# Attention inside the projection's stage, a joined opening, and a final norm that sums turned rows

**Profile.** How to read it: one execution, slowest core, us unless ns; L and a number is a source line. 1 busy time by engine, 2 the same in 40 slices (tenths; PEclk the granted TensorE clock), 3 DMA queues, 4 the chain that set the end, 5 groups by cost and what they waited for, 6 DMA issues and landing times. The chain is left out here.

```text
span 1408.7 us, 21948 instructions
## 1 busy us (share of the span) xinstructions
PE 1240.6 (88%) x8829; PEld 870.8 (62%) x8829; DVE 504.6 (36%) x1136; ACT 350.5 (25%) x848; POOL 405.4 (29%) x724
## 2 busy tenths in 40 slices
PE   4799988999999999889599898899987794999997
PEld 2455865877788778635355565655775553566655
DVE  2530068555566655553411011310215424111114
ACT  2451144222222221242311111211126422111112
POOL 0100057554455533101133341000007611343411
PEclk9899989999999999999799999999988997999997
DMA  9852042766666622608579997795210077888852
GB/s 366 242 165 104 0 130 72 232 194 180 196 201 200 211 48 65 200 23 312 147 305 370 378 387 272 248 131 169 94 60 1 2 300 221 317 292 280 294 187 84
DMA packets 202581, 270.48 MB, mean 192 GB/s; under 512 B 94347, under 2 KB 155931, under 8 KB 186864
## 3 DMA queue, kind: packets, MB, share of 16 engines
q1 hardware_dynamic: 164208, 224.26, 47.3%
q0 software_dynamic: 18016, 34.34, 7.3%
q10 hardware_dynamic: 20256, 10.48, 3.7%
HBM read 302.73 MB, written 32.12 MB: 238 GB/s over the span
## 5 line engine op out<-in xcount | busy, mean ns | idle before, releaser
L2228 PE MATMUL psum<-ring,slab 128*64 128x256 f32 x896 | 187.4, 388 | 3.9 <-ACT slab L2389 2.3
L2228 PE MATMUL psum<-slab 128*64 128x256 f32 x832 | 170.2, 379 | 0.0
L2228 PEld LDWEIGHTS psum<-ring,slab 128*64 128x64 f32 x896 | 115.1, 140 | 58.7 <-issue 17.1
L2256 PE MATMUL psum<-ring,ws 128*64 128x512 f32 x224 | 97.5, 612 | 22.9 <-issue 14.4
L2228 PEld LDWEIGHTS psum<-slab 128*64 128x64 f32 x832 | 107.1, 137 | 3.6 <-issue 1.0
L2256 PE MATMUL psum<-slab,ws 128*64 128x512 f32 x208 | 90.9, 616 | 2.0 <-issue 2.0
L2439 DVE TENSOR_TENSOR ws<-ws,psum 128x256 f32<-128x256 f32 (+1 forms) x28 | 17.2, 614 | 203.5 <-PE psum L2228 190.7
L2722 POOL TENSOR_SCALAR ws<-ws 128x384 f32<-128x384 f32 x32 | 39.4, 1243 | 150.9 <-DVE ws L2792 150.9
L1269 DVE TENSOR_TENSOR ws<-psum,causal 128x512 f32<-128x512 f32 x96 | 63.6, 686 | 45.7 <-PE psum L875 44.6
L2351 POOL DMA_INDIRECT slab<-moe_w,slab x66 | 66.3, 1004 | 36.7 <-issue 18.3
L2256 PEld LDWEIGHTS psum<-ring,ws 128*64 128x64 f32 x224 | 27.6, 140 | 71.0 <-issue 71.0
(11 more groups left out here) (386 smaller groups left out, 2430.0 us busy)
## 6 DMA issues: line engine op xcount, KB each, us to landing
ring<-moe_w SPq DMA_DIRECT2D x84, 1024.0 KB
ring<-ada_w SPq DMA_DIRECT2D x46, 1024.0 KB, 9.2
ws<-inverses SPq DMA_DIRECT2D x48, 256.0 KB, 4.1
slab<-moe_w SPq DMA_DIRECT2D x12, 1024.0 KB, 9.4
ring<-na_w_qkv SPq DMA_DIRECT2D x12, 1024.0 KB
slab<-y_rows SPq DMA_DIRECT2D x12, 512.0 KB, 6.0
ring<-rwkv_w_r SPq DMA_DIRECT2D x4, 1024.0 KB
ring<-rwkv_w_k SPq DMA_DIRECT2D x4, 1024.0 KB
```

Source lines behind the costliest of these rows:

```text
L2228: last = nc.tensor.matmul(k.psum[BT * g:BT * g + BT, h_bank(s, kind), 0:DE], cols_[s % 2][:, c, BT * g:BT * g + BT], w[g][:, c, :], start= ...
L2256: last = nc.tensor.matmul(k.psum[BT * g:BT * g + BT, 5 + half, :], turned_hid[s % 2][:, P * f + BT * g:P * f + BT * g + BT], w[g][:, f, 51 ...
```

**Timings so far.**

- time, median of 3 runs: 1417.29 us
- profiled execution: its time, its span: 1410.52 us, 1408.7 us
- TensorE matmuls busy: 1240.6 us (88%)
- VectorE / ScalarE / GpSimd busy: 504.6 / 350.5 / 405.4 us
- mean granted TensorE clock: 0.948 of full speed

**Computes.**

```python
for i in range(2):
    h = rmsnorm(y, norm_mix[i]) * (1 + scale) + shift          # adaLN: silu(c) @ ada_w + ada_b
    if i == 0:
        o, state = rwkv_time_mix(h, ...)                        # h + (neighbours' mean - h) * mu, projections, scan
    else:
        q, k, v = split(h @ w_qkv)                              # 16 heads of 64
        o_ctx = softmax(q_ctx k_ctx / 8) v_ctx @ w_o
        o_lat = softmax([q_lat k_lat / 8 + bias, q_lat k_cached / 8]) [v_lat, v_cached] @ w_o
    y = y + gate * o
    y = y + gate2 * hier_moe(modulate(y, norm_ffn[i]))          # routed: gather tokens, w1, w3, silu, w2, scatter
return rmsnorm(y, final_norm), state, k_ctx, v_ctx
```

**Patch.** Four things are changed. `phase_attention` is gone: its instructions follow the QKV projection in the same block, V's last two pieces are multiplied behind the scores of chunks 0 and 1, and the cached keys are turned before V's second piece is finished. `phase_ada` and the RWKV projection share a block, and the neighbour sums of the first mix are made for chunks 0-1, 2-3 and 4-7. Side piece 5 is loaded after the first gather. Of the norms behind the experts, the one of layer 0 sums all eight chunks of squares by matmul, without pairs; the final one turns the rows first, squares them in PSUM with a running sum and keeps the turned rows for the output.

```diff
 def attention_stage(k, norm):                       # was qkv_stage
 ...
     def bank(o):
-        return k.psum[:, o % 6, :]
+        return k.psum[:, o % 6 if o < 22 else 4 + (o - 22) % 4, :]
 ...
+        project(9, 19)
+        pe.wait_ge(kc_ok, 1)
+        pe.wait_ge(q_lat, 8)
+        for c in range(2):
+            for half in range(2):
+                if c == 0:
+                    pe.wait_ge(read_out, 20 + 2 * half)
+                scores(c, half)
+            project(10 + c, 22 + 3 * c)
+        pe.wait_ge(read_out, 28)
+        for c in range(LAG, DC + LAG):
+            if c < DC:
+                scores(c, 0)
+            turn(c - LAG)
+            if c < DC:
+                scores(c, 1)
+            values(c - LAG)
 ...
+        for o in range(22):
+            take(o)
+        for c in range(DC + LAG):
+            for u in range(4):
+                if c < DC:
+                    exps(c, u)
+                if c >= LAG and u < 2:
+                    turn_out(c - LAG, u)
+            if c < 2:
+                for o in range(22 + 3 * c, 25 + 3 * c):
+                    take(o)
 ...
+            ada_vector(dve)
             for i, mu in enumerate(MU):
                 for c in range(DC):
+                    if i == 0 and c == 0:
+                        dve.wait_ge(norm.moved, 5)
+                        add_sides(0, 2)
+                        dve.wait_ge(step, 6)
+                    if i == 0 and c == 2:
+                        norm.shift_on(dve, nc.vector, (5,), norm.moved_dve)
+                        dve.wait_ge(norm.moved, 7)
+                        dve.wait_ge(norm.moved_pool, 2)
+                        add_sides(2, 4)
+                        dve.wait_ge(step, 12)
 ...
             for n in range(first + NS - 2, first + NS):
-                load_piece(k, sp, n, n)
+                load_piece(k, sp, n, first - DC)
 ...
-            router.store(sp)
 ...
     def sync(sp):
+        sp.wait_ge(gathered0, 16)
+        load_side(k, sp, layer, range(5, 6))
 ...
-        pe.wait_ge(x_added, 4)
-        for i in range(2):
-            pe.wait_ge(paired, i + 1)
-            norm.mean_of(i, squares[:, 2 * i, :])
-        for c in range(4, DC):
-            pe.wait_ge(norm.squared, c + 1)
-            norm.mean_of(c, squares[:, c, :])
         if mod_at is not None:
+            for c in range(DC):
+                pe.wait_ge(norm.squared, c + 1)
+                norm.mean_of(c, squares[:, c, :])
             norm.broadcast(pe)
         else:
+            for j, (bank, lo, hi) in enumerate(turned_parts):     # chunks 0-3, 4-6, 7
+                pe.wait_ge(x_added, 2 * hi)
+                for n in range(NT):
+                    for c in range(lo, hi):
+                        last = nc.tensor.transpose(turned_x(j, n)[:, P * (c - lo):P * (c - lo) + P], x[:, c, P * n:P * n + P], k.ident[:])
+                    last.then_inc(x_turned, 1)
 ...
+            for j in range(3):
+                for n in range(NT):
+                    act.wait_ge(x_turned, 3 * NT if j == 2 else NT * j + n + 1)
+                    if j or n:
+                        act.wait_ge(part_ok, NT * j + n)
+                    src = turned_x(j, n)
+                    nc.scalar.activation(squared[:, 0:src.shape[1]], src, ACT.Square, accum_out=sums[:, n, j:j + 1]).then_inc(part_ok, 1)
```

More of the change, by code:

```diff
@@ L494, in phase_ada @@
     squares = k.act3(S_AF)
[L496 to L527, removed]
-            for g in range(4):
[L529 to L554, removed]
@@ new lines, in tensor @@
+    def tensor(pe):
+        for c in range(DC):
+            if c < NS:
+                w = take_piece(k, pe, first + c)
+            else:
+                pe.wait_ge(k.head_in[c - NS], 16)
+                w = k.head[c - NS]
+            for g in range(4):
+                last = nc.tensor.matmul(k.psum[32 * g:32 * g + 32, 0, :], k.silu_c[:, c, 2:34], w[:, 512 * g:512 * g + 512],
+                                        start=c == 0, stop=c == DC - 1)
+            last.then_inc(multiplied, 1)
+            if c < NS:
+                k.used[first + c] = (multiplied, c + 1)
+            if c == 4:
+                norm.mean_of_total(pe, 3)
+            if c == 5:
+                norm.broadcast(pe)
+        pe.wait_ge(copied, 1)
+        for t in range(4):
+            last = nc.tensor.transpose(k.psum[:, 1, P * t:P * t + P], rows[:, P * t:P * t + P], k.ident[:])
+        last.then_inc(turned, 1)
@@ new lines, in sync, with scalar, gpsimd @@
+    def sync(sp):
+        prefetch(k, sp, first, first + DC - 2)
+    def scalar(act):
+        norm.warm_root()
+        for g in range(4):
+            nc.scalar.activation(squares[:, 2 * g:2 * g + 2, :], norm.x[:, 2 * g:2 * g + 2, :], ACT.Square).then_inc(norm.squared, 1)
+        norm.take_root(act, 1)
+        act.wait_ge(multiplied, DC)
+        nc.scalar.copy(rows, k.psum[:, 0, :]).then_inc(copied, 1)
+    def gpsimd(pool):
+        norm.shift_on(pool, nc.gpsimd, (3, 4), norm.moved_pool)
@@ new lines, in vector @@
+    def vector(dve):
+        for i, m in enumerate((4, 2)):
+            dve.wait_ge(norm.squared, 4) if i == 0 else dve.wait_ge(norm.added, 1)
+            nc.vector.tensor_tensor(squares[:, 0:m, :], squares[:, 0:m, :], squares[:, m:2 * m, :], ALU.add).then_inc(norm.added, 1)
+        dve.wait_ge(norm.added, 2)
+        nc.vector.tensor_tensor(norm.total, squares[:, 0, :], squares[:, 1, :], ALU.add).then_inc(norm.added, 1)
+        norm.invert(dve)
+        norm.scale(dve)
+        dve.wait_ge(turned, 1)
+        bias = k.vec[:, V_ADAB:V_ADAB + 16].rearrange("p (g t) -> p g t", g=4)
+        nc.vector.tensor_tensor(k.mod[:, 0:16, :].rearrange("p (g t) s -> p g t s", g=4), acc,
+                                bias.unsqueeze(3).to_broadcast([P, 4, 4, 2]), ALU.add).then_inc(added, 1)
+        dve.wait_ge(added, 1)
+        norm.gains()
+        norm.shift_on(dve, nc.vector, (6, 7), norm.moved_dve)
@@ L2155, in expert_stage, with turned_x @@
     norm = Norm(k, name, x_slab, S_Y, S_PF, v_gain, mod_at, (0, 7))
-    squares, gained, paired = k.act3(S_PF), k.act3(S_Y), k.sem(f"moe{layer}_paired")
-    names = ("gained", "gain_in", "turned", "act_out", "dve_out", "stored")
-    x_gained, gain_in, out_turned, act_out, dve_out, stored = (k.sem(f"moe{layer}_x_{n}") for n in names)
+    squares, gained = k.act3(S_PF), k.act3(S_Y)
+    names = ("gained", "gain_in", "turned", "gained_turned", "part_ok", "sums_ok", "act_out", "dve_out", "stored")
+    x_gained, gain_in, x_turned, gained_turned, part_ok, sums_ok, act_out, dve_out, stored = (
+        k.sem(f"moe{layer}_x_{n}") if mod_at is None else None for n in names)
+    sums, total, squared = k.ws[:, 6180:6189].rearrange("p (n j) -> p n j", n=NT), k.ws[:, 6190:6193], k.slab[:, S_Y, 2 * D:2 * D + 512]
+    turned_parts = [(1, 0, 4), (4, 4, 7), (7, 7, 8)]
+    def turned_x(j, n):
+        bank, lo, hi = turned_parts[j]
+        return k.psum[:, 7, P * n:P * n + P] if j == 2 else k.psum[:, bank + n, 0:P * (hi - lo)]
     gain_row, out = k.slab[:, S_PB, 0:D], k.tok3(S_PF)
@@ L2371, in gpsimd @@
         pool.wait_ge(y_out1, 16 * (LAST // 2))
[L2372 to L2378, removed]
+        if mod_at is None:
+            for c in range(4):
+                pool.wait_ge(x_added, 2 * c + 2)
+                nc.gpsimd.tensor_scalar(gained[:, c, :], x[:, c, :], norm.gain[:, c:c + 1], None, ALU.mult).then_inc(x_gained, 1)
         if mod_at is not None:
@@ L2405, in scalar @@
         norm.warm_root()
[L2406 to L2409, removed]
         if mod_at is not None:
+            for c in range(DC):
+                act.wait_ge(x_added, 2 * c + 2)
+                nc.scalar.activation(squares[:, c, :], x[:, c, :], ACT.Square).then_inc(norm.squared, 1)
+            norm.take_root(act, DC)
             norm.shift_act(act, ACT_SHIFTS)
         else:
+            for j in range(3):
[5 more added lines that the diff above has]
+                    nc.scalar.activation(squared[:, 0:src.shape[1]], src, ACT.Square, accum_out=sums[:, n, j:j + 1]).then_inc(part_ok, 1)
+            act.wait_ge(sums_ok, 1)
+            nc.scalar.activation(norm.root, total, ACT.Sqrt, bias=k.eps[:], scale=1.0 / D).then_inc(norm.rooted, 1)
             act.wait_ge(norm.inverted, 1)
             for n in range(NT):
-                act.wait_ge(out_turned, 2 * n + 1)
-                nc.scalar.mul(out[:, n, 0:512], k.psum[:, 1 + n, :], norm.inverse[:, n:n + 1]).then_inc(act_out, 1)
+                act.wait_ge(gained_turned, n + 1)
+                nc.scalar.mul(out[:, n, 0:512], turned_x(0, n), norm.inverse[:, n:n + 1]).then_inc(act_out, 1)
     def vector(dve):
@@ L2466, in vector @@
         else:
+            dve.wait_ge(part_ok, 3 * NT)
+            nc.vector.tensor_reduce(total, sums, AX.X, ALU.add).then_inc(sums_ok, 1)
+            norm.invert(dve)
             dve.wait_ge(norm.inverted, 1)
@@ L2469, in vector, with attention_stage @@
             for n in range(NT):
```

(249 more changed lines are left out.)

286 lines of the change are left out of this document (47 added, 239 removed).

**Predicted.** TensorE was taken to bound the kernel (1240.6 of 1408.7 us busy), so its idle time counts: attention 10 + end 6 + layer 0's norm 2 + opening 2 + gathers 2 = 22 us, from 1417.29 to about 1395 us, range 1386 to 1404.

**Outcome.** The kernel now needs 1.5% less time.

The changed kernel takes 1396.26 us (median; 1392.99 to 1401.9) against 1417.43 us: ratio 0.9853, 95% interval 0.982 to 0.9885, so 21.2 us less. The profiled executions lie nearer together, 1392.99 us now and 1410.52 us before; what follows accounts for that pair, whose spans differ by 1408.7 - 1390.9 = 17.8 us.

What follows compares the result with a forecast made beforehand.

Steps and rivals of the forecast that it cites:

- the block's end that was counted as gone: Attention's start: the block's end ahead of the scores was to lie under V's last two pieces, over 20 us of matmuls.
- the price of the first scores: Attention's start: the scores of the first two chunks were to stay, at about 3.4 us each.
- the size of the gathers: Gathered rows, awaited 21.8 us in both layers: losing a competing 1 MB load was counted as 1 us each.
- the condition of the opening: Opening: the 2 us go only if the receptance weights have landed when the first mixed chunk is ready.
- Attention, 10 us predicted: Attention's start, 16.8 us before: some 9 us go, 1 us more because first probabilities are ready when chunk 2 begins.
- V's last matmuls over the exponentials: Attention's start: waits for the exponentials now lie under the last two V pieces, over 20 us of matmuls.
- Final norm, 6 us predicted: The end: ScalarE squares turned rows as they arrive, nine reads of at most about 0.7 us; last outputs near 1398.5.
- Gathers, 1 us in each layer predicted: TensorE's waits for gathered rows, 21.8 us in both layers: a competing 1 MB load goes, 1 us gained each.
- Opening, 2 us predicted: TensorE's 6.9 us wait for the first mixed chunk: no block's end and fewer neighbour sums save 2 us.
- Norm of layer 0, 2 us predicted: Norm behind layer 0's experts: 48 instructions without GpSimd's pair sums end about 2 us sooner than 36 waiting for pairs.
- The slow ways that were feared: Late last expert side piece in both layers, exponentials blocking V's banks: 13 us each, about 1421 us; chance of slower 0.03.

**Why the total came out as predicted, and which of its steps did not.**

The prediction was 1395 us, from 22 us of gains in five terms; 1396.26 us was measured. The main cause of the 21 us is three cuts in TensorE's idle time: the start of attention (10.6 us in the traces, of which 1.6 are lost right behind it), the final norm (6.6 us), and the waits for gathered rows (6.9 us, of which 6.1 show in the length of their stages). That makes 21.7 us; in the two profiled executions, which differ by 17.8 us, the other stages took 3.9 us back, 3.2 of them in the scan. Put into the kernel before one at a time the three gave time ratios of 0.9952, 0.9949 (the gathers) and 0.9945 (the norms), each uncertain by about 0.0035; multiplied these make 0.9847, and the full change measured 0.9853. That the total fell within 1.3 us of the forecast is in part luck: four steps missed (the block's end that was counted as gone, the price of the first scores, the size of the gathers, the condition of the opening), and their errors cancelled.

**Attention, 10 us predicted, 10.6 measured in its stage.** With this part alone the stage from QKV to the output projection shrank by 10.5 us. The main mechanism, V's last matmuls over the exponentials, was right: with attention in the same block but behind all of V the stage shrank only by 2.7 us and TensorE waited 3.28 and 2.56 us for the exponentials. Two steps were wrong in it. The block's end ahead of the scores was counted as gone; it moved. TensorE waited 3.97 us there before and 1.46 us at attention's own end; now it waits 3.63 us at the end of the joined block, so of 5.43 us only 1.8 went. And the clock has fallen to 0.50 by the end of that wait, so the first 64 matmul records of the output projection take 22.52 us instead of 20.88, which takes 1.6 us back: 9.0 us are left, and the block's end gave next to nothing. In return two chunks' scores were priced at 3.4 us each, as they ran at a granted clock of 0.50; between V's matmuls each takes 1.8 us at 1.00.

**Final norm, 6 us predicted, 6.6 measured.** Nine squares of turned rows take 5.6 us (1376.85 to 1382.49) and the root starts 0.23 us behind the last square; before, GpSimd's pair sums queued behind its gain products, the last 30 records of mean matmuls ran at a granted clock of 0.50 (6.56 us), and the turnings followed in series. From the first residual add to the last output 7.6 us went; the last stores took 1.0 us longer.

**Gathers, 1 us in each layer predicted; undersized.** That a load in front of the row store holds up the gather was right; its size was the step that failed. TensorE's two waits fell from 9.42 and 12.34 us to 6.58 and 8.25, 6.9 us together. With only the sixth side piece of the experts' weights loaded behind the first gather they fell to 15.9 us together. The size is that of the loads. In layer 0 that piece alone, 1 MB issued ahead of the last two of the three row stores, stretched the wait for the store from 8.23 to 10.22 us. In layer 1 the piece, issued 3.2 us ahead of the last store, and behind it the final norm's gains (0.5 MB), which moved with it, stretched it from 8.56 to 12.30 us. The Trainium skill, "DMA: Bandwidth & Descriptors", section "Queues, rings and completion order", says that each DMA engine takes turns between the queues that have work, packet by packet; by that rule a load and a store from different issuers slow each other, and the trace agrees with these 2.0 and 3.7 us.

**Opening, 2 us predicted "if the receptance weights have landed"; 0.65 us measured.** They had not. Mixing was ready sooner and TensorE waited 6.3 us for the weights. With the opening joined alone it started at 43.16 us, released by the load; with 2 MB of the weights left out it started 4.61 us behind the modulation instead of 6.66, released by the mixing. The step that failed was the condition: the mixing was the last wait of the kernel before, but the load came right behind it.

**Norm of layer 0, 2 us predicted; about 2 us at like clocks, none in the profiled pair.** The pair sums on GpSimd are gone and the sums over channels are all matmuls. From the first residual to the root the full change took 9.20 us and the kernel before 9.08, but TensorE's clock fell from 1.00 to 0.50 earlier now, 4.2 us into the stretch and not 6.5. Where it fell late, 6.6 us in, with only the norms changed, the stretch took 7.02 us, 2.1 less than the 9.08; where it fell early with the pairs kept (4.3 us in, with only the opening joined), it took 10.98 us, 1.8 more than the 9.20. The mean matmuls start 1.36 us behind the first residual, where they started 3.27 us behind it and waited 1.74 us for the first pair. So the term held, and the clock took it back in the full change's trace; what sets the moment of the fall stays open.

**Not in the sum.** The scan took 3.2 us longer in the profiled run of the full change (404.35 against 401.19), with the same instructions. The stretch from 244 to 256 us, before and after (columns: stretch, its length, busy time and instructions by engine, clock, DMA share, GB/s):

```profile
244.00:256.00 12.00, 11.89 (x120) 11.10 (x120) 7.32 (x20) 5.32 (x14) 9.81 (x30) 1.00 0.93 344
```

```profile
244.00:256.00 12.00, 12.00 (x59) 11.82 (x60) 6.49 (x15) 2.05 (x5) 9.43 (x32) 0.50 0.92 342
```

In 12 us there are 59 matmul records instead of 120, at half the granted clock, while TensorE was busy throughout. The cuts did not cause that: with attention alone the scan took 407.97 us and with the side piece alone 408.42, though in both all that runs up to its end is the same as before; with the norms alone it took 402.06. The slow ways that were feared did not show: TensorE's waits for side pieces of the experts were 8.9 us before (7.3 and 1.6) and 8.4 us after (4.9 and 3.5), and behind V's last groups TensorE waited only 0.46 us for ScalarE's copies.

**What to carry to other kernels.**

When a stage starts with a round trip through several engines (scores, exponentials, sums), keep some of the stage before in hand and multiply it in the gaps: 7.8 us here, against 2.7 us for joining the blocks alone. Ask of each wait that you remove which wait stands right behind it, where a block's end moves to, and at what clock TensorE starts behind it. Before a short stretch is compared between two traces, see where the clock fell in each. A prefetch that is needed late should not be issued just ahead of a store that everything waits for.

**What the runs showed of the hardware that was not expected.**

The clock that TensorE is granted goes with differences in unchanged code that are as large as the parts of this change: the scan took 401.19 to 408.42 us in eight traces of the same instructions. In the four of up to 402.06 us the mean granted clock of the scan was 0.97; in the four from 404.35 us on it was 0.95 to 0.96, and in each of these TensorE ran at half clock for 10 to 14 us between 240 and 258 us, in the full change for 12 us while busy without a pause. The Trainium skill, "TensorE: Matmul & The Clock Gate", section "Part 1: The HAM clock gate (the "warmup" mystery)", gives two levels, 1.2 GHz when idle and 2.4 GHz when busy. The scores agree with it (0.50 behind an idle stretch of 3.97 us, 1.00 behind V's matmuls), and so does the output projection behind the 3.63 us wait. The scan's slow stretch, with 12.00 of 12.00 us busy, does not follow from idleness in it. Shortly ahead of it TensorE waited for a DMA, 1.26 to 3.20 us in the four slow scans and 0.82 to 1.30 in the others; no run here changes that wait alone, so whether it did it stays open. In the norm of layer 0 the clock fell with no idle time ahead of it at all: in the full change TensorE shows none from 894.02 us on, and the clock went to 0.50 at 911.2 us, while it was at the mean matmuls of one column.
